# Reordering the beginning of an eight-core decoder-layer kernel: gains spread by a matmul, low parts taken from PSUM, fp32 copies and transposes moved

## The edit

The gains come as one row of 4 KB on ScalarE's own DMA queue; two matmuls with a row of ones spread them over the partitions into PSUM, and ScalarE copies them to SBUF. Chunk 2 of x is loaded between the two halves of the first weight block, and chunks 0 to 3 have a semaphore each. The high parts of a pair of chunks are taken first for features 0 to 511, then for 512 to 1023. VectorE subtracts them from PSUM itself, and the fp32 copy (`x_keep`) is made after that. Transposes of the next pair stand after feature block 7, 5 and 5, not after 3 in each pair. The 20 warm-up matmuls become 6, 18 and 3, around the spreading and behind the first transposes.

```diff
-WARM_UP = 20
+WARM_EARLY = 6
+WARM_LATE = 18
+WARM_TURNED = 3
+TURN_AFTER = (7, 5, 5)
...
             load_x_nat(0)
             load_x_nat(1)
-            sp.dma_start(gain_row[:, :], gain1_in).then_inc(gain1_loaded, 16)
             load_w0(0)
+            load_x_nat(2)
             load_w0(1)
-            for c in range(2, NT):
+            for c in range(3, NT):
                 load_x_nat(c)
...
-            def x_parts(c):
-                act.wait_ge(x_turned, c + 1)
-                cols = slice(c % 4 * P, (c % 4 + 1) * P)
+            def w0_hi(j):
+                act.wait_ge(w0_loaded[j], 16)
+                for i in range(2):
+                    copy(ops[2 * j + i][:, HI, :], w1_part(0, 2 * i + j)).then_inc(op_hi, 1)
+
+            def x_hi(q):
                 for j in range(2):
-                    src = ps[:, 2 * (c % 2) + j, :].rearrange("p (k t) -> p k t", k=KH)
-                    copy(xc["B%d%d" % (j + 1, c // 4 + 1)][:, HI, :, cols], src)
-                    ins = copy(bt[:, 2 * j + c // 4, :, cols], src)
+                    for c in (2 * q, 2 * q + 1):
+                        act.wait_ge(x_turned, 2 * c + j + 1)
+                        copy(x_block(c, j, HI), turned_bank(c, j)).then_inc(x_hi_done, 1)
+
+            def x_keep(q):
+                for j in range(2):
+                    act.wait_ge(x_split, 4 * q + 2 * j + 2)
+                    for c in (2 * q, 2 * q + 1):
+                        ins = copy(bt[:, 2 * j + c // 4, :, c % 4 * P:(c % 4 + 1) * P], turned_bank(c, j))
                 ins.then_inc(x_copied, 1)
...
+            act.dma_start(gain_row[0:1, :], gain1_in).then_inc(gain1_loaded, 16)
             act.wait_ge(consts_ready, 1)
             load_table(ACT.Sqrt)
+            act.wait_ge(gain1_spread, 1)
+            copy(gain_row[:, :], unit(1)).then_inc(gain1_ready, 1)
             first_square(0)
             first_square(1)
             first_roots(0)
-            for j in range(2):
-                act.wait_ge(w0_loaded[j], 16)
-                for i in range(2):
-                    copy(ops[2 * j + i][:, HI, :], w1_part(0, 2 * i + j)).then_inc(op_hi, 1)
-                if j == 0:
-                    first_square(2)
-                    first_square(3)
-                    first_roots(1)
-            x_parts(0)
-            x_parts(1)
+            w0_hi(0)
+            first_square(2)
+            x_hi(0)
+            w0_hi(1)
+            first_square(3)
+            first_roots(1)
+            x_keep(0)
             first_square(4)
             first_square(5)
             first_roots(2)
-            x_parts(2)
-            x_parts(3)
+            x_hi(1)
             first_square(6)
+            x_keep(1)
             first_square(7)
             first_roots(3)
-            for c in range(4, NT):
-                x_parts(c)
+            x_hi(2)
+            x_keep(2)
+            x_hi(3)
+            x_keep(3)
...
-            def x_lo(c):
-                cols = slice(c % 4 * P, (c % 4 + 1) * P)
-                dve.wait_ge(x_copied, c + 1)
+            def x_lo(q):
                 for j in range(2):
-                    tile = xc["B%d%d" % (j + 1, c // 4 + 1)]
-                    ins = lo_part(tile[:, LO, :, cols], bt[:, 2 * j + c // 4, :, cols],
-                                  tile[:, HI, :, cols])
-                ins.then_inc(x_split, 1)
+                    for i, c in enumerate((2 * q, 2 * q + 1)):
+                        dve.wait_ge(x_hi_done, 4 * q + 2 * j + i + 1)
+                        lo_part(x_block(c, j, LO), turned_bank(c, j), x_block(c, j, HI))\
+                            .then_inc(x_split, 1)
...
             first_inverse(0)
             x_scale(0)
             x_scale(1)
-            for i in range(4):
-                lo_of(i, w1_part(0, 2 * (i % 2) + i // 2))
+            w0_lo(0)
+            x_lo(0)
+            w0_lo(1)
             first_inverse(1)
             x_scale(2)
             x_scale(3)
-            x_lo(0)
+            first_inverse(2)
             x_lo(1)
-            first_inverse(2)
             x_scale(4)
             x_scale(5)
+            first_inverse(3)
             x_lo(2)
-            x_lo(3)
-            first_inverse(3)
             x_scale(6)
             x_scale(7)
-            for c in range(4, NT):
-                x_lo(c)
+            x_lo(3)
...
+            def spread_gain():
+                pe.wait_ge(gain1_loaded, 16)
+                for half in range(2):
+                    ins = pe.matmul(ps[:, 2 + half, :], ones_row[0:1, :],
+                                    gain_row[0:1, half * BANK:(half + 1) * BANK], start=True, stop=True)
+                ins.then_inc(gain1_spread, 1)
+
             def turn_x(q):
+                wait(pe, x_copied, q)
                 for c in (2 * q, 2 * q + 1):
                     pe.wait_ge(x_scaled, c + 1)
-                    wait(pe, x_copied, c - 1)
...
                 for q in range(4):
                     half, cols = q // 2, slice(q % 2 * PAIR, (q % 2 + 1) * PAIR)
-                    pe.wait_ge(x_split, 2 * q + 2)
                     for k in range(KD):
+                        if k % KH == 0:
+                            pe.wait_ge(x_split, 4 * q + 2 * (k // KH) + 2)
...
-                        if k == KH - 1 and q < 3:
+                        if q < 3 and k == TURN_AFTER[q]:
                             turn_x(q + 1)
...
-            for _ in range(WARM_UP):
-                pe.matmul(ps[:, 7, 0:P], ident[:, :], ident[:, :], start=True, stop=True)
+            warm(WARM_EARLY)
+            spread_gain()
+            warm(WARM_LATE)
             turn_x(0)
+            warm(WARM_TURNED)
             plain_first()
```

More of the change, by code:

```diff
@@ L220, in trunk @@
         blocks = at(at_blocks, "blocks", [P, 8, BANK], F32)
+        ones_row = at(at_blocks + 16 * KB, "ones_row", [P, P], F32)
         square_junk = at(at_blocks, "square_junk", [P, 4, D], F32)
@@ L334, in trunk @@
         xt_loaded, xt_last_loaded = sem("xt_loaded"), sem("xt_last_loaded")
-        x_nat_loaded = [sem("x_nat_loaded%d" % q) for q in range(NT // 2)]
-        gain1_loaded = sem("gain1_loaded")
+        x_nat_loaded = [sem("x_nat_loaded%d" % i) for i in range(6)]
+        gain1_loaded, gain1_spread = sem("gain1_loaded"), sem("gain1_spread")
+        gain1_ready = sem("gain1_ready")
         w0_loaded = [sem("w0_loaded%d" % j) for j in range(2)]
@@ L355, in trunk @@
         x_scaled, x_turned, x_copied = sem("x_scaled"), sem("x_turned"), sem("x_copied")
-        x_split = sem("x_split")
+        x_hi_done, x_split = sem("x_hi_done"), sem("x_split")
         t_added, t_hi, t_split = sem("t_added"), sem("t_hi"), sem("t_split")
@@ L428, in used_by, with turned_bank, x_block @@
             return products, A_PRODUCTS + (GROUPS - 1) * ri + j + 1
+        def turned_bank(c, j):
+            return ps[:, 2 * (c % 2) + j, :].rearrange("p (k t) -> p k t", k=KH)
+        def x_block(c, j, part):
+            tile = xc["B%d%d" % (j + 1, c // 4 + 1)]
+            return tile[:, part, :, c % 4 * P:(c % 4 + 1) * P]
         def w1_part(s, which):
@@ L512, in load_x_nat @@
             def load_x_nat(c):
-                sp.dma_start(x_nat[:, c, :], x_in[c * P:(c + 1) * P, :]).then_inc(x_nat_loaded[c // 2], 16)
+                sp.dma_start(x_nat[:, c, :], x_in[c * P:(c + 1) * P, :]).then_inc(x_nat_loaded[c if c < 4 else c // 2 + 2], 16)
             def load_w0(j):
@@ L624, in _ @@
         def _(pool):
+            pool.memset(ones_row[:, :], 1.0)
             pool.memset(ones2[:, :], 1.0)
@@ L703, in first_square @@
             def first_square(c):
-                act.wait_ge(x_nat_loaded[c // 2], 32)
+                act.wait_ge(x_nat_loaded[c if c < 4 else c // 2 + 2], 16 if c < 4 else 32)
                 if c >= 4:
@@ L1163, in x_scale @@
                 if c == 0:
-                    dve.wait_ge(gain1_loaded, 16)
+                    dve.wait_ge(gain1_ready, 1)
                 dve.wait_ge(first_r, c // 2 + 1)
@@ L1303, in weight_sums_down, with w0_lo @@
                     sub(z12[:, j, :], z12[:, j, :], z2[:, j, :]).then_inc(s4_ready, 1)
+            def w0_lo(j):
+                for i in range(2):
+                    lo_of(2 * j + i, w1_part(0, 2 * i + j))
             first_inverse(0)
@@ L1313, in _ @@
             x_scale(3)
-            x_lo(0)
+            first_inverse(2)
             x_lo(1)
-            first_inverse(2)
             x_scale(4)
             x_scale(5)
+            first_inverse(3)
             x_lo(2)
-            x_lo(3)
-            first_inverse(3)
             x_scale(6)
             x_scale(7)
-            for c in range(4, NT):
-                x_lo(c)
+            x_lo(3)
             lo_raw(1, 0, A11)
             lo_raw(1, 1, A21)
-            dve.wait_ge(x_split, NT)
+            dve.wait_ge(x_copied, NT // 2)
             sub(bt[:, 0, :, :], bt[:, 1, :, :], bt[:, 0, :, :]).then_inc(t_added, 1)
@@ L1762, in spread_rows, with warm @@
```

(14 more changed lines are left out.)

## What the kernel has to compute

```python
def _rmsnorm(x, g):
    y = x * lax.rsqrt(jnp.mean(x * x, axis=-1, keepdims=True) + 1e-6)
    return y * g

def _swiglu(h, w_in, w_out):                 # D_MODEL = 1024, D_FF = 2816
    gate, up = jnp.split(h @ w_in, 2, axis=-1)
    return (jax.nn.silu(gate) * up) @ w_out

def reference(x, ...):                       # x is (1, 1024, 1024) float32, one layer
    x = x + 0.5 * _swiglu(_rmsnorm(x, norm_ffn1), w_ffn1_in, w_ffn1_out)
    x = x + _hybrid_mixer(_rmsnorm(x, norm_mix), ...)      # attention, pooling, short convolution
    x = x + 0.5 * _swiglu(_rmsnorm(x, norm_ffn2), w_ffn2_in, w_ffn2_out)
    return _rmsnorm(x, norm_final)
```

## The kernel as it stood

| what | value |
|---|---|
| median of 3 runs | 947.0 us (946.44 to 947.4) |
| span of the profiled execution, slowest core | 945.6 us (939.7 to 945.6 over the cores) |
| TensorE matmul, busy | 911.4 us, 96% |
| VectorE, busy | 671.6 us, 71% |
| ScalarE, busy | 451.2 us, 48% |
| TensorE busy from 10 to 30 us | 2.16, 1.24, 0.00 and 2.30 us in stretches of 5 us |
| granted clock in the same stretches | 0.74, 0.84, 0.50, 0.50 of full speed |
| granted clock from 35 us on | 1.00 in each stretch of 5 us up to 80 us |
| 16 transposes of a pair at full clock, at 42.41 us | 1.91 us |
| three subtractions of `bt`, at 59.40 us | 6.93 us |
| landing of `x_nat` chunks 2 and 3 that ScalarE waits for | 17.3 us |

### Profiler output for the unedited kernel

The page is one execution under the profiler, slowest core; times in us unless marked ns, Lnnn a source line. Parts: engine busy times, 40 slices in busy tenths (PEclk is TensorE's granted clock), DMA queues, the critical chain, the costliest instruction groups (busy, mean ns, idle before and its releaser), DMA issues.

```text
span 945.6 us, 12130 instructions; the slowest of 8 cores (939.7 to 945.6 us)
## 1 busy us (share of the span) xinstructions
PE 911.4 (96%) x4712; PEld 777.7 (82%) x4712; DVE 671.6 (71%) x999; ACT 451.2 (48%) x693; POOL 7.3 (1%) x22
## 2 busy tenths in 40 slices
PE   4789999999999999999999999999999999999997
PEld 3788888888888888888787888888889998769996
DVE  3669766766776767666457876777926876889895
ACT  4544443443443443444343444466724634687773
POOL 0000000000000000000000000000100000000000
PEclk8899999999999999999999999999999999999998
DMA  8102331482324213321799323233402430799990
GB/s 270 65 4 98 133 100 67 130 267 71 100 89 146 100 67 125 122 87 56 226 319 319 115 93 119 79 133 112 144 1 90 153 115 1 223 339 345 344 329 22
DMA packets 28584, 135.25 MB, mean 143 GB/s; under 512 B 2576, under 2 KB 2640, under 8 KB 17008
## 3 DMA queue, kind: packets, MB, share of 16 engines
q1 hardware_dynamic: 28032, 133.50, 42.0%
q0 software_dynamic: 352, 0.73, 0.2%
q10 hardware_dynamic: 144, 0.26, 0.1%
HBM read 113.77 MB, written 20.71 MB: 142 GB/s over the span
## 4 chain that ended last, share of the span: by engine, by line
PE 86%; DVE 6%; DMA 4%; ACT 2%; issue 1%; SPq 0%; ACTq 0%; DVEq 0%
PE ps L1744 82%; DMA x_nat<-in_x 1%; DMA raw<-hidden 1%; PE ps L1951 1%; DMA zone<-in_w_out 1%; DVE w_cols L1101 1%; DVE xc_B L1101 1%; DVE op L1101 1%; ACT bt L660 1%; ACT xc_B L660 1%; DVE pt L1101 1%; DVE blocks L1095 1%; PE ps L2015 0%; PE ps L1953 0%; DMA hidden<-blocks 0%
## 5 line engine op out<-in xcount | busy, mean ns | idle before, releaser
L1744 PE MATMUL ps<-xc_B,op 128*128 128x512 f32 (+1 forms) x1008 | 218.4, 373 | 16.6 <-DVE xc_B L1101 16.6
L1744 PE MATMUL ps<-xc_T,op 128*128 128x512 f32 x960 | 224.7, 389 | 2.1 <-ACT part L660 2.0
L1744 PEld LDWEIGHTS ps<-xc_B,op 128*128 128x128 f32 x1008 | 178.7, 192 | 49.1 <-DVE xc_B L1101 17.4
L1744 PEld LDWEIGHTS ps<-xc_T,op 128*128 128x128 f32 x960 | 180.0, 188 | 40.6 <-ACT part L660 3.3
L1744 PE MATMUL ps<-op,op 128*128 128x512 f32 x924 | 210.3, 389 | 0.3 <-DVE op L1101 0.3
L1744 PEld LDWEIGHTS ps<-op,op 128*128 128x128 f32 x924 | 173.2, 188 | 37.2 <-DVE op L1101 1.3
L1101 DVE TENSOR_TENSOR op<-raw,op 128x512 fp32r<-128x512 f32 x205 | 139.4, 686 | 48.3 <-ACT op L660 48.1
L660 ACT ACTIVATE op<-raw 128x512 fp32r<-128x512 f32 x205 | 127.2, 624 | 96.4 <-PE ps L1744 87.0
L660 ACT ACTIVATE part<-ps 128x512 f32<-128x512 f32 x80 | 47.8, 597 | 121.2 <-PE ps L1744 121.2
L660 ACT ACTIVATE op<-zone 128x512 fp32r<-128x512 f32 x77 | 48.6, 631 | 98.8 <-PE ps L1744 93.6
L1101 DVE TENSOR_TENSOR op<-zone,op 128x512 fp32r<-128x512 f32 x77 | 53.0, 689 | 51.1 <-ACT op L660 51.1
(11 more groups left out here) (198 smaller groups left out, 909.9 us busy)
## 6 DMA issues: line engine op xcount, KB each, us to landing
raw<-in_w_in SPq DMA_DIRECT2D x43, 1024.0 KB, 14.0
raw<-hidden SPq DMA_DIRECT2D x14, 1024.0 KB, 4.9
hidden<-blocks SPq DMA_DIRECT2D x11, 1280.0 KB, 6.6
raw<-in_w_out SPq DMA_DIRECT2D x11, 1024.0 KB, 20.8
zone<-in_w_out SPq DMA_DIRECT2D x8, 1024.0 KB, 16.2
raw<-in_wm_in SPq DMA_DIRECT2D x8, 1024.0 KB, 4.9
hidden<-blocks SPq DMA_DIRECT2D x11, 512.0 KB, 2.8
raw<-hidden SPq DMA_DIRECT2D x7, 768.0 KB, 4.1
```

Source lines behind the costliest of these rows:

```text
L1744: ins = pe.matmul(dst, w_of(a, k), x_of(b, k), start=first and k == ks[0] and (a, b) == PASSES[0], stop=last and k == ks[-1] and (a, b) == ...
```

## On the chip

Run time went down by 1.4%.

| | before | after |
|---|---|---|
| median | 946.72 us (945.75 to 947.4) | 934.11 us |
| ratio after/before | | 0.9861, 95% interval 0.9847 to 0.9875 |
| span of the profiled execution | 945.6 us | 931.1 us |

The change makes the kernel 12.6 us faster (946.72 - 934.11; by the ratio 13.2 us of 947). The measured time lies inside the forecast of 933.0 us, range 930.0 to 938.0.

What follows compares the result with a forecast made beforehand. Bound: a chain through DMA, ScalarE and VectorE, TensorE waiting. Terms: 11 us earlier start, 2 clock, 3 later waits, less about 0.6: first block 15.4 us earlier; less 1.4 for things in the way: 933.0 us, range 930.0 to 938.0.

Steps and rivals of the forecast that it cites:

- The bound: First block: chain through DMA, ScalarE and VectorE binds; TensorE waits 16.6 us for low parts, 4.4 us before first transposes.
- The first product at 16.6 us, 11 us earlier: Start of first block: transposes from 12.8 us, low parts about 16.6, so TensorE starts near 16.6 us, not 27.7: 11 us.
- Full clock for the first products, 2 us: First block's first 24 products: 5.41 us at half clock should become 3.14 us, as later ones take: 2 us.
- Two of three later waits vanish and one of 1.5 us stays: Later pairs of first block: of three 1.7 us waits two vanish, one of about 1.5 us stays: 3 us.
- The end of the first block near 49 us: End of first block: the first product ends near 49 us instead of 64.4, 15.4 us earlier.
- the second weight half: In the first block: about 0.6 us taken off the saving for the second half of the first weight block.
- VectorE's slack covers the subtractions that come late: After first block: 6.93 us of subtractions start evacuation some 4 us later against TensorE; 6.7 us slack before seven-product step covers it.
- 1.4 us off for things in the way: Whole kernel: 1.4 us taken off the saving for things in the way, none of them named.

## Afterwards

### Why the prediction was right in the time and wrong in one step

The main cause: TensorE stood still in the first block because the parts of x reached it late, and the change removes that. The first block ended 14.6 us earlier in the median of the cores (62.9 to 48.4 us; cores differ by some 2 us), and the kernel became 12.6 us faster (946.72 to 934.11 us). Two terms of 7 and 10 us make up most of it. Reordering the lists of the first pair alone, in the kernel before, ended the block at 55.9 us, 7.0 us earlier. Putting the fp32 copies back ahead of the low parts, so that VectorE waits for all writes of a pair, with the transposes back in their old place, ended it at 58.4 us, 10.0 us later than after, and the kernel took 944.04 us, 9.9 us more (9.6 by the ratios). The steps add up to 17.0 and not 14.6 us. The spreading of the gains takes about 2.0 us back on the median core; the rest, with the warm-up counts and a semaphore for each of the first chunks, was not tried alone.

Point by point:

- **The bound.** That TensorE waited for low parts (16.6 us in four waits, 11.5 the longest) because ScalarE and VectorE had work for chunks 2 and 3 ahead of the first pair's: right. The waits are 1.8 us after. With the order undone in the kernel after, the wait ahead of the first product was 5.4 us again and the block ended 6.3 us later.
- **The first product at 16.6 us, 11 us earlier: too early on most cores.** It started at 18.37 us on five cores and at 16.6 to 16.8 us on three, so the term is 9.3 us on core 1 (27.70 to 18.36). The step that failed is the cost of spreading the gains by matmuls, which the forecast put at nothing: it had the transposes start at 12.8 us, as before, and the second chunk scaled at 14.0. On the five cores the two spreading matmuls took 3.78 us and ScalarE copied their result for 1.02 us ahead of its first square. That square began at 9.75 us, later than the 7.80 us of core 1 before, and the second chunk was scaled at 15.91 us on core 7. On the three cores the matmuls took 2.0 to 2.2 us, the first square began at 8.0 to 8.2 us, and the forecast was met. With the gains loaded as before, the first squares began at 5.26 us and the first product at 17.17 us on core 1.
- **Full clock for the first products, 2 us: right.** 24 took 5.41 us at a clock that began at 0.50 before; 48 take 6.00 us at 1.00 after, so the term is 2.4 us.
- **Two of three later waits vanish and one of 1.5 us stays: right,** it measured 1.46 us. The forecast took 3 us for this, where three waits of 1.7 us less one of 1.5 are 3.6. Of the two reasons given, feature halves and earlier transposes, the place of the transposes is hardly one: put back after block 3, the first block ended 0.8 us later and the waits stayed away. They came back, three of 1.65 us, when the low parts had to wait for all writes of the pair, fp32 copies and both halves. That gives up two things at once, the low parts taken from PSUM and the start on a feature half. By estimate either would do: low parts from PSUM are ready 2.1 us behind the transposes, under the 3.1 us of 24 products, and a start on a half saves four ScalarE writes, 1.9 us, more than the wait of 1.7. Which one does is not shown. The price for VectorE of reading PSUM is nothing: four low parts take 2.48 us from PSUM after and took 2.49 us from SBUF before. The Trainium skill, "VectorE: DVE Perf Modes", the section on the perf-mode tier table, has `tensor_tensor` at the same 1x mode for fp32 in SBUF and for any operand in PSUM, and the trace agrees.
- **The end of the first block near 49 us: right in the number,** 48.61 us on the slowest core, and partly by luck. The first product came 1.8 us late there, and from it to the end of the block 6.5 us were saved (36.7 to 30.2 us) where the forecast had 4.4. The 2.1 us more are 0.4 from the clock, 0.6 from the sum of the waits and 0.6 for the second weight half, which did not show; the rest is small.
- **VectorE's slack covers the subtractions that come late: right, with a small rest.** VectorE's evacuation starts 4.6 us behind the end of the block, 1.9 before, so 2.7 us later against TensorE where the forecast had some 4. The last operand for the first seven-product step is ready 4.6 us ahead of it. But a wait of 0.62 us for ScalarE stands in front of that step, so that it starts 13.9 us earlier in the median, not 14.6 (90.1 to 76.2 us).
- **1.4 us off for things in the way: the size came out, but the forecast named nothing behind it.** On the slowest cores of the profiled executions the first block ended 15.8 us earlier and the span 14.5 us (945.6 to 931.1), 1.3 us less. The medians of the runs are 12.6 us apart; the interval of the ratio, 0.9847 to 0.9875, is 11.8 to 14.5 us of 947.

My first theory in the experiments was worse than the prediction. I held the order for the main cause and the fp32 copies for a minor term, 3 to 6 us. With only the low parts made to wait for the copies, the first block ended at 67.0 us, 18.6 us later and past the kernel before. The transposes stood late there, so that no product (ahead of the second pair) or only 12 (ahead of the later ones) were left to hide a chain of eight ScalarE writes and the low parts. The four waits were 3.1 to 4.5 us, with the granted clock down to 0.50 in places.

### What to carry to other kernels

When an engine waits on a short operation, read which work stands ahead of it in its engine's list: a list in program order ties it to transfers and pairs that it doesn't need. A copy that nobody needs soon belongs behind the operand that TensorE waits for, even if that operand must then be read from PSUM. Count what the new producer of an operand puts ahead of it: with two small matmuls and a copy for the gains the first product came at 18.36 us on core 1, with the gains loaded at 17.17. Parts of a change that look separate can hold together: late transposes gained 0.8 us with the short chain and cost 8.6 us (67.0 - 58.4) with the long one, so undo them singly and together.

### What was not expected of the hardware

The same spreading matmuls took two lengths on different cores of one run. On core 2 of the kernel after they took 2.13 us (timeline, first 10 us):

```profile
5.02 2.13 PE L1798 MATMUL ps<-gain_row,ones_row 1*128 1x512 f32 x4
...
8.11 1.05 ACT L722 ACTIVATE square_junk<-x_nat 128x1024 f32<-128x1024 f32 x1
```

On core 7 they took 3.78 us. The windows from 9 to 10 us, columns as above, are first core 2's and then core 7's:

```profile
9.00:10.00 1.00, 1.00 (x12) 1.00 (x11) 0.00 (x0) 1.00 (x3) 0.00 (x0) 1.00 1.04 250
...
9.00:10.00 1.00, 1.00 (x6) 1.00 (x7) 0.00 (x0) 1.00 (x2) 0.00 (x0) 1.00 1.03 289
```

In that microsecond core 7 has 6 matmul records of the warm-up where core 2 has 12, though the granted clock is listed as 1.00 on both, so early in the span that column does not tell the rate; the records' own durations do. Cores 0, 2 and 4 had the short form, began their products at 16.6 to 16.8 us instead of 18.4, and had spans of 925.4 to 925.5 us; the others had 929.5 to 931.1 us. Of these 4 to 6 us, 1.6 to 2.0 are there at the end of the first block. On each of the five late cores a wait of 0.9 to 2.0 us for a ScalarE copy, between 430 and 520 us, adds to it, and the three early cores have none. Why a start 1.8 us later meets that wait was not tried.

The long form was seen only in kernels with the spreading matmuls. Over five of them (each executed and read once), 29 of 40 cores took 3.78 us for them and had 7 matmul records from 8 to 10 us; the other 11 took 2.0 to 2.4 us and had 20 or 21. With the gains loaded as before, all eight cores had 13 to 21 records in that stretch. What makes a core take the one form or the other stays open.
